# Twelve taps of a depthwise convolution as 32-column products over copies shifted by DMA

### Which function is being tuned?

```python
def _conv_mixer(h, w_in, dw, db, ln_g, ln_b, w_out):
    a, b, g = jnp.split(h @ w_in, 3, axis=-1)
    y = a * jax.nn.sigmoid(b)
    y = lax.conv_general_dilated(          # depthwise, 31 taps, padding 15 on either side
        y, dw[:, None, :].astype(y.dtype), window_strides=(1,),
        padding=[(CONV_WIDTH // 2, CONV_WIDTH // 2)],
        dimension_numbers=('NWC', 'WIO', 'NWC'),
        feature_group_count=BRANCH) + db
    y = jax.nn.silu(_layernorm(y, ln_g, ln_b)) * jax.nn.silu(g)
    return y @ w_out
...
h = _rms(x, norm_g[i]) * (1.0 + sc) + sh
x = x + gt * _conv_mixer(h, ...)           # then a pooling mixer, then attention, retention and a feed-forward part
```

### What does the change do?

The taps on TensorE go from four to twelve a channel block, those of VectorE from 26 to 18. For the twelve, sixteen DMAs of GpSimd a pair of blocks copy `ypad` into `spread`: the 32 channels of group g come four times, on partitions 32s, each shifted by s tokens. One product of 128 rows and 32 columns then sums four taps of 32 channels, and the four groups g write four groups of columns; three such sets make twelve taps. Their weights (`quad`) are built once by GpSimd at the start. VectorE adds up the first six blocks of `y_sb`, and of the squares, so that each mean takes three products. The low parts of tiles 4, 6 and 8 are made by VectorE. `conv_taps(j)` moves into the second tile of the next pair, between its high and its low products.

```diff
-PE_TAPS = (4, 4, 4, 4)
+QUADS = 3
+PE_TAPS = (4 * QUADS,) * 4
+FIRST_PE_TAP = CONV_W - 4 * QUADS
+SPREAD_W = T + 4 * (QUADS - 1)
+SPREAD_DMAS = 16
...
-DMA_LOW = tuple(range(N_CONV + 3, N_CONV + 12))
+DMA_LOW = tuple(N_CONV + i for i in (3, 5, 7, 9, 10, 11))
...
-            for i, n in enumerate(DMA_LOW):
-                pool.wait_ge(w_negated, i + 1)
+            pool.wait_ge(const_in_s, 16)
+            for k in range(KB):
+                dw = c_stage[:, C_QDW + 4 * QUADS * k:C_QDW + 4 * QUADS * (k + 1)].rearrange("p (i g) -> p i g", g=4)
+                nc.gpsimd.tensor_tensor(quad[k], c_stage[:, C_QEYE:C_QEYE + 32].unsqueeze(1).unsqueeze(1).broadcast_to([P, QUADS, 4, 32]),
+                                        dw.unsqueeze(3).broadcast_to([P, QUADS, 4, 32]), ALU.mult).then_inc(quads_built, 1)
+
+            def low_by_dma(n):
+
+                pool.wait_ge(w_negated, DMA_LOW.index(n) + 1)
                 pool.dma_start(w_lo[:, n % 2].bitcast(F32), w_raw[:, n % 2], accum_op=ALU.add).then_inc(lo_added[n % 2], 16)
+
+            def spread_y(j):
+
+                pool.wait_ge(y_ready, 2 * j + 2)
+                if j == 0:
+
+                    pool.wait_ge(consts_done, 1)
+                    pool.wait_ge(quads_built, KB)
+                else:
+                    pool.wait_ge(pe_taps_done, 2 * j)
+                for s in range(4):
+                    for g in range(4):
+                        t = FIRST_PE_TAP + s
+                        pool.dma_start(spread[32 * s:32 * s + 32, :, g, :], ypad[32 * g:32 * g + 32, :, t:t + SPREAD_W]).then_inc(y_spread, 16)
+
+            for j in range(4):
+                low_by_dma(N_CONV + 2 * j + 3)
+                spread_y(j)
+            low_by_dma(N_CONV + 10)
+            low_by_dma(N_CONV + 11)
...
-            def tile_lows_last(n, quarter, src_hi=h_hi, src_lo=h_lo):
+            def tile_lows_last(n, quarter, src_hi=h_hi, src_lo=h_lo, amid=None):
...
+                if amid is not None:
+                    amid()
                 split_done(pe, n)
...
+            def conv_stat():
+
+                pe.wait_ge(sq_added, 5)
+                pe.wait_ge(root_ready, 1)
+                nc.tensor.matmul(at_ps[:, STAT_BANK[1], :], mean_m[:, :], rs[:, :], start=True, stop=False, skip_group_check=True)
+                for k in (6, 7):
+                    pe.wait_ge(sq_ready, 8 + k + 1)
+                    nc.tensor.matmul(at_ps[:, STAT_BANK[1], :], mean_m[:, :], sq[:, k % SQ_RING, :], start=False, stop=(k == 7),
+                                     skip_group_check=True).then_inc(sq_used, 1)
...
             def conv_taps(j):
 
-                pe.wait_ge(y_ready, 2 * j + 2)
-                pe.wait_ge(diag_ready, 2 * j + 2)
+                pe.wait_ge(y_spread, 16 * SPREAD_DMAS * (j + 1))
+                pe.wait_ge(quads_built, KB)
                 if j:
 
                     pe.wait_ge(conv_step, CONV_BEFORE[j])
                 for m in range(2):
-                    for i in range(PE_TAPS[j]):
-                        t = CONV_W - PE_TAPS[j] + i
-                        last = nc.tensor.matmul(at_ps[:, 1 + m, :], diag[:, diag_at[j % 2] + PE_TAPS[j] * m + i, :],
-                                                ypad[:, m, t:t + T], start=(i == 0), stop=(i == PE_TAPS[j] - 1),
-                                                skip_group_check=True)
+                    for i in range(QUADS):
+                        for g in range(4):
+                            last = nc.tensor.matmul(at_ps[32 * g:32 * g + 32, 1 + m, :], quad[2 * j + m][:, i, g, :],
+                                                    spread[:, m, g, 4 * i:4 * i + T], start=(i == 0), stop=(i == QUADS - 1),
+                                                    skip_group_check=True)
                     last.then_inc(pe_taps_done, 1)
...
-            for j in range(1, 4):
-                for n in (N_CONV + 2 * j, N_CONV + 2 * j + 1):
-                    if n in DMA_LOW:
-                        tile_lows_last(n, mod_quarter)
-                    else:
-                        tile(n, n % 2, h_hi, h_lo, third_ready, quarter=mod_quarter)
-                conv_taps(j - 1)
-            tile_lows_last(N_CONV + 8, mod_quarter)
-            conv_taps(3)
-            tile_lows_last(N_CONV + 9, mod_quarter)
-            conv_sums(range(6))
-            tile_lows_last(N_CONV + 10, mod_quarter)
-            conv_sums(range(6, KB))
+            tile(N_CONV + 2, 0, h_hi, h_lo, third_ready, quarter=mod_quarter)
+            tile_lows_last(N_CONV + 3, mod_quarter, amid=lambda: conv_taps(0))
+            for j in range(2, 5):
+                tile_lows_last(N_CONV + 2 * j, mod_quarter)
+                tile_lows_last(N_CONV + 2 * j + 1, mod_quarter, amid=lambda j=j: conv_taps(j - 1))
+            conv_sums()
...
-            tile(N_CONV + 11, 1, h_hi, h_lo, quarter=square_all, every=2)
+            tile_lows_last(N_CONV + 10, conv_stat_third)
+            tile(N_CONV + 11, 1, h_hi, h_lo)
...
-            for j in range(3):
-                gate(j)
+            gate(0)
+            gate(1)
             for k in range(KB):
                 act.wait_ge(centred, k + 1)
                 squares(1, k, y_sb[:, k, :])
             inverse_root(1)
+            gate(2)
...
+            def add_y(j):
+
+                for k in range(2 * j, 2 * j + 2):
+                    if k == 1:
+                        nc.vector.tensor_tensor(rs[:, :], y_sb[:, 0, :], y_sb[:, 1, :], ALU.add).then_inc(y_added, 1)
+                    elif k > 1:
+                        dve.wait_ge(y_added, k - 1)
+                        nc.vector.tensor_tensor(rs[:, :], y_sb[:, k, :], rs[:, :], ALU.add).then_inc(y_added, 1)
+
             for j in range(4):
...
+                else:
+                    split(n + 2, n % 2)
                 done(n + 1)
...
                     dve.wait_ge(conv_step, CONV_BEFORE[j])
+                    dve.wait_ge(y_spread, 16 * SPREAD_DMAS * j)
...
+                add_y(j - 1)
                 convolve(j, 1, CONV_W - PE_TAPS[j])
...
-            dve.wait_ge(conv_summed, KB)
-            for k in range(KB):
-                nc.vector.tensor_tensor(y_sb[:, k, :], y_sb[:, k, :], at_ps[:, 0, :], ALU.subtract).then_inc(centred, 1)
-            done(N_CONV_OUT - 2)
-            split(N_CONV_OUT, N_CONV_OUT % 2)
+            dve.wait_ge(conv_summed, 1)
+            for j in range(4):
+                for k in (2 * j, 2 * j + 1):
+                    nc.vector.tensor_tensor(y_sb[:, k, :], y_sb[:, k, :], at_ps[:, 0, :], ALU.subtract).then_inc(centred, 1)
+                if j:
+                    add_squares(1, j - 1)
             root_there(1)
```

More of the change, by code:

```diff
@@ L246 @@
 C_SEL = C_POOL + 4 * 16
-N_CONST = C_SEL + 2 * MAX_SET
+C_QEYE = C_SEL + 2 * MAX_SET
+C_QDW = C_QEYE + 32
+N_CONST = C_QDW + KB * QUADS * 4
 O_SEL = 0
@@ L300, in build_program @@
         early_chunk = [mod_chunk[:, i] for i in range(CHUNK_RING)]
-        early_chunk += [place(f"early_chunk_{i}", var + (16 + 4 * i) * K, 2 * MOD_G, F32)[:, :].rearrange("p (k c) -> p k c", k=2)
-                        for i in range(2, 2 + EARLY_RING - CHUNK_RING)]
+        early_chunk += [place(f"early_chunk_{i}", var + (92 + 4 * i) * K, 2 * MOD_G, F32)[:, :].rearrange("p (k c) -> p k c", k=2)
+                        for i in range(EARLY_RING - CHUNK_RING)]
         csil = blocks(place("csil", v + 12 * K, KB * PAD_W, F32), PAD_W)
@@ L319, in build_program @@
         c_stage = place("c_stage", var + 8 * K, N_CONST, F32)
-        diag_at = (0, 2 * max(PE_TAPS[0], PE_TAPS[2]))
-        assert diag_at[1] + 2 * max(PE_TAPS[1], PE_TAPS[3]) <= 24
-        diag = blocks(place("diag", var + 12 * K, 24 * P, F32), P)
+        spread_at = var + (8 * (T + 2 * PAD) + 31) // 32 * 32
+        spread = place("spread", spread_at, 8 * SPREAD_W, F32)[:, :].rearrange("p (m g t) -> p m g t", m=2, g=4)
+        quad_at = [spread_at + 32 * SPREAD_W + 512 * QUADS * k for k in range(KB - 1)] + [v + 16 * K]
+        assert quad_at[-2] + 512 * QUADS <= v
+        quad = [place(f"quad_{k}", o, 128 * QUADS, F32)[:, :].rearrange("p (i g c) -> p i g c", i=QUADS, g=4) for k, o in enumerate(quad_at)]
         PW = T + 2 * POOL_PAD
@@ L426, in build_program @@
         first_tap = sem("first_tap")
-        diag_ready, pe_taps_done = sem("diag_ready"), sem("pe_taps_done")
-        conv_summed, centred = sem("conv_summed"), sem("centred")
+        quads_built, y_spread, pe_taps_done = sem("quads_built"), sem("y_spread"), sem("pe_taps_done")
+        y_added, conv_summed, centred = sem("y_added"), sem("conv_summed"), sem("centred")
         ln_t, ln_silu, ln_y = sem("ln_t"), sem("ln_silu"), sem("ln_y")
@@ L492, in split_done @@
                 engine.wait_ge(w_hi_done, n + 1)
-                engine.wait_ge(lo_added[n % 2], 16 * (DMA_LOW.index(n) // 2 + 1))
+                engine.wait_ge(lo_added[n % 2], 16 * len([i for i in DMA_LOW if i <= n and i % 2 == n % 2]))
             else:
@@ L688, in stat_of_half @@
```

(68 more changed lines are left out.)

### What does the profiler show before the change?

How to read it: one execution, slowest core, us unless ns; L and a number is a source line. 1 busy time by engine, 2 the same in 40 slices (tenths; PEclk the granted TensorE clock), 3 DMA queues, 4 the chain that set the end, 5 groups by cost and what they waited for, 6 DMA issues and landing times.

```text
span 818.7 us, 11403 instructions; the slowest of 8 cores (811.9 to 818.7 us)
## 1 busy us (share of the span) xinstructions
PE 794.8 (97%) x4796; PEld 596.7 (73%) x4796; DVE 475.8 (58%) x691; ACT 267.8 (33%) x373; POOL 38.4 (5%) x72
## 2 busy tenths in 40 slices
PE   5899999999999999999999999999999999999997
PEld 2576665667578888787899789888887787665554
DVE  0459999999787788956688554628244230220001
ACT  4136324442572553323335132422331013111101
POOL 0000000001001000110010011101000000000000
PEclk9999999999999999999999999999999999998887
DMA  8989968636507424584482999897756899999992
GB/s 249 301 301 268 283 201 256 180 103 145 162 29 250 162 90 167 182 280 154 132 286 79 325 338 299 271 319 242 246 198 209 268 329 340 341 346 342 334 315 84
DMA packets 34611, 192.58 MB, mean 235 GB/s; under 512 B 3840, under 2 KB 4096, under 8 KB 18176
## 3 DMA queue, kind: packets, MB, share of 16 engines
q1 hardware_dynamic: 24768, 151.74, 55.5%
q0 software_dynamic: 9360, 38.80, 16.7%
q10 hardware_dynamic: 432, 1.31, 0.4%
HBM read 182.13 MB, written 0.26 MB: 223 GB/s over the span
## 4 chain that ended last, share of the span: by engine, by line
PE 69%; DVE 21%; DMA 4%; ACT 3%; issue 2%; SPq 1%; DVEq 0%; ACTq 0%
PE ps L1021 19%; DVE y_sb L1891 17%; PE ps L626 9%; PE ps L628 8%; PE ps L627 8%; PE ps L669 7%; PE ps L676 4%; DMA gs_sb<-mod_stream 2%; DMA y_sb<-mod_stream 2%; PE at_ps L1181 2%; PE at_ps L988 1%; PE at_ps L1113 1%; PE at_ps L1127 1%; PE at_ps L1101 1%; PE at_ps L1141 1%
## 5 line engine op out<-in xcount | busy, mean ns | idle before, releaser
L1891 DVE SCALAR_TENSOR_TENSOR y_sb<-ypad,cols,y_sb 128x512 f32<-128x512 f32 x208 | 138.2, 748 | 1.4 <-ACT y_sb L1423 1.4
L626 PE MATMUL ps<-h_hi,w_hi 128*128 128x512 f32 (+1 forms) x304 | 115.3, 379 | 2.5 <-DVE h_lo L1817 1.7
L628 PE MATMUL ps<-h_hi,w_lo 128*128 128x512 f32 (+1 forms) x304 | 110.4, 363 | 0.0
L627 PE MATMUL ps<-h_lo,w_hi 128*128 128x512 f32 (+1 forms) x304 | 110.3, 363 | 0.0
L669 PE MATMUL ps<-h_hi,w_hi 128*128 128x512 f32 x240 | 97.2, 405 | 0.0
L669 PE MATMUL ps<-h_lo,w_hi 128*128 128x512 f32 x240 | 93.7, 390 | 0.0
L1021 PE MATMUL ps<-w_raw,h_own 128*64 128x256 f32 x736 | 91.0, 405 | 0.8 <-DVE h_own L2071 0.8
L1021 PEld LDWEIGHTS ps<-w_raw,h_own 128*64 128x64 f32 x736 | 53.7, 144 | 32.3 <-issue 3.1
L1552 ACT ACTIVATE y_copy<-ps 128x256 f32<-128x256 f32 x35 | 13.4, 384 | 175.9 <-PE ps L1021 175.9
L626 PEld LDWEIGHTS ps<-h_hi,w_hi 128*128 128x128 f32 x304 | 57.5, 189 | 16.9 <-issue 6.1
L1280 ACT ACTIVATE w_hi<-w_raw 128x2048 fp32r<-128x2048 f32 x28 | 53.4, 1909 | 41.7 <-PE ps L628 33.5
(11 more groups left out here) (266 smaller groups left out, 1250.1 us busy)
## 6 DMA issues: line engine op xcount, KB each, us to landing
w_raw<-w_stream SPq DMA_DIRECT2D x119, 1024.0 KB, 10.9
mod_chunk<-mod_stream POOLq DMA_DIRECT2D x56, 512.0 KB, 6.9
w_lo<-w_raw POOLq DMA_DIRECT2D x9, 1024.0 KB, 9.6
mod_chunk<-mod_stream SPq DMA_DIRECT2D x15, 512.0 KB, 5.5
early_chunk<-mod_stream SPq DMA_DIRECT2D x9, 512.0 KB, 7.5
y_sb<-mod_stream SPq DMA_DIRECT2D x8, 512.0 KB, 13.8
gs_sb<-mod_stream SPq DMA_DIRECT2D x8, 512.0 KB, 18.1
w_raw<-w_stream SPq DMA_DIRECT2D x6, 512.0 KB, 19.8
```

The source lines that it names most:

```text
L626: nc.tensor.matmul(out_ap, a_hi, b_hi, start=start, stop=False, skip_group_check=True)
L627: nc.tensor.matmul(out_ap, a_hi, b_lo, start=False, stop=False, skip_group_check=True)
L628: last = nc.tensor.matmul(out_ap, a_lo, b_hi, start=False, stop=stop, skip_group_check=True)
L1891: nc.vector.scalar_tensor_tensor(y_sb[:, k, :], src[:, t:t + T], cols[:, w + t:w + t + 1], y_sb[:, k, :], ALU.mult, ALU.add).then_inc(conv ...
```

### How long did it take before?

| what | value |
|---|---|
| time, median of three | 821.1 us |
| the profiled execution: span of its slowest core | 818.7 us |
| span of the eight cores | 811.9 to 818.7 us |
| busy TensorE (PE) | 794.8 us (97%) |
| busy VectorE (DVE) | 475.8 us (58%) |
| busy ScalarE (ACT) | 267.8 us (33%) |
| GpSimd (POOL) | 38.4 us (5%) |
| chain that ended last | PE 69%, DVE 21%, DMA 4%, ACT 3% |
| granted TensorE clock, 60 to 330 us | 1.00 |

### What happened to the run time?

Run time went up by 4.1%.

The changed kernel takes 857.0 us (median) beside 821.9 us of the kernel before, measured alongside: ratio 1.0414, 95% interval 1.0386 to 1.0442. It is about 35 us slower; the forecast was 811 us.

What follows compares the result with a forecast made beforehand. It took full TensorE to bound the conv stage: 14 to 16 us shed, some 4 us of new waits against it, a microsecond or two back, net about 10 us less. It predicted 811 us, range 800 to 828.

Steps and rivals of the forecast that it cites:

- TensorE is full in the conv stage, so only what it sheds counts: Conv stage: of VectorE's 10.4 us a pair saved little counts by itself; TensorE, full with tiles and taps, decides.
- TensorE sheds 14 to 16 us: Conv stage: taps fall 5 to 7 us from 28.9, the two means 9 us from 7.3 and 7.1.
- The sixteen copies take 16 to 21 us from `ypad` to landing: Conv stage, each pair: DMAs of 2.1 MB, about 19 us to hide them, waits 0 to 2 us, some 4 in all.
- The strongest way to the other side: Conv stage: DMAs take about 27 us, waits 8 us a pair, 32 against 15 saved, 838 us; slower overall given 0.21.
- The chain behind the last pair (means, root, gated product) gives another microsecond or two back: End of the conv stage: means, root and gated product behind the last pair save another microsecond or two.
- The later stages move up as they are: After the conv stage: later stages simply start earlier, unchanged, with net about 10 us less.

### Why was the prediction wrong?

The main cause of the slowdown is that TensorE, which was full before, waits 42.6 us for the shifted copies (16.1, 11.7, 8.5 and 6.3 us, one wait a pair of channel blocks) and then runs at half clock for a while after each wait. With the copies left out and all the rest of the change kept, the kernel took 807.2 us, beside 857.0 with them and 821.1 before.

- *TensorE is full in the conv stage, so only what it sheds counts.* Right. VectorE had 64 taps less and merely waited longer for TensorE (16.1 us in the first pair); with the copies left out the kernel gained 13.9 us, about what TensorE shed.
- *TensorE sheds 14 to 16 us (taps 28.9 to 22 to 24 us, two means from 14.4 to 5.4).* Right as work at full clock. Without the copies the taps took 21.5 us, a little under the forecast. In the changed kernel the two means took 5.9 us instead of 14.4. That is 15.9 us shed, of which 13.9 showed in the time. With the copies in place the taps took 30.4 us, by the clock.
- *The sixteen copies take 16 to 21 us from `ypad` to landing, TensorE has about 19 us to hide them in, so it waits 0 to 2 us a pair.* This is the step that failed. From `ypad` to the taps it took 35.1, 33.3, 29.7 and 23.0 us, and TensorE waited 16.1, 11.7, 8.5 and 6.3. The time to hide in was about right: 19.0 us in the first pair (35.1 - 16.1), 17 to 22 in the others. The landing was sized from one row, 9.6 us for a 1 MB DMA over 128 partitions. That row fits the 1 MB low part of a weight tile, which the forecast had counted ahead of the copies: in the first pair 11.6 us passed from `ypad` to the first copy packet, 3.1 of them a wait for ScalarE's negated copy that the forecast left out. What it leaves for the sixteen copies, 6 to 11 us, was the mis-sized term: their packets ran for 22.9 us. Two runs show what they cost. With the same bytes in the same packet size copied over all 128 partitions by four DMAs, the packets took 161 ns instead of 295, the first pair's copies ran for 14.5 us, and the kernel took 819.2 us with the low part still ahead. With the copies issued ahead of the low part, and nothing else changed, the kernel took 822.6 us, and the first pair's taps started 22.5 us after `ypad` instead of 35.1. Either remedy brings most of the copying under the time to hide in (12.9 and 12.1 us of waits left), so each alone gives back 34 to 38 of the 49.8 us that the copies cost, and the two gains can't be added.
- *The strongest way to the other side was copies of 27 us, 32 us of waiting, 838 us.* The right mechanism, undersized. It also left out what a wait does to the clock: in the changed kernel the granted clock was 0.50 from 90 to 106 us, the later part of the first wait and most of the taps behind it, where the kernel before had 1.00 throughout the stage. With the waits filled by products that nobody reads, the clock stayed at 1.00, the taps took 21.4 us instead of 30.4, and the kernel 847.5 us instead of 857.0.
- *The chain behind the last pair (means, root, gated product) gives another microsecond or two back.* TensorE waited 1.0 us in it, as before. The 2 us between 15.9 shed and 13.9 gained could be this term; no run shows it by itself.
- *The later stages move up as they are.* They did move with the conv stage: 573 us of the profiled span before, 570 after.

The sum from the measured terms: 42.6 us of waits and 9.6 of clock, less 13.9 of work saved, is 38 us; the measured loss is 35. The conv stage alone, in the profiled executions, grew by 38 us, and the rest was 3 us shorter.

On the 32 partitions the Trainium skill, page "SBUF — State Buffer", section "Door 1: The DMA port swizzle", says that DMA bandwidth depends on how many of 16 ports the partitions reach, and that partitions 0 to 31 reach eight of them. The ratio of the packets here, 295 to 161 ns, agrees with half the ports. That it is the ports, and not the number of copies or their crossing between partitions, no run here shows by itself; packets of the first of the sixteen copies still took 161 to 175 ns in pairs 1 to 3. On the other queue's packets, 159 to 272 ns, the Trainium skill's page "DMA: Bandwidth & Descriptors", section "Issuing engines are not separate DMA queues", says that DMAs of all issuing engines end up on the same 16 engines and interleave. The trace agrees: from 79 to 101 us of the changed kernel the packets of the hardware queue took 51.9% of the 16 engines' time and those of GpSimd's queue 43.1%.

Not tried: both remedies together, four copies of 32 partitions or sixteen over 128 (which would part the number of copies from their partitions), low parts of those tiles on VectorE, and fewer copied bytes.

### What carries over to other kernels?

When a change puts a DMA between two steps of a full engine, size it from the moment its source is ready to its last packet: what waits first in its issuing program, what lies ahead of it in its queue, and into how many copies of how many partitions it is cut; a 1 MB row over 128 partitions says nothing about sixteen copies of 32. Issue the urgent DMA ahead of the one with slack: here two swapped lines were worth 34 us. And count a hole on TensorE as more than its length: four holes of 42.6 us in sum cost 9.6 us more in clock here.

### What did the runs show of the hardware?

- Four 32-column products over 128 rows and 512 float32 columns, in four groups of columns, take 0.90 us together (21.5 us for 24 sets), as much as one product of 128 columns (28.9 us for 32, 0.90). The groups do run at once.
- Sixteen copies between SBUF partitions, each confined to 32 source and 32 target partitions and issued back to back, took 262 to 309 ns a packet of 4,160 bytes (median by pair), beside 161 to 179 for four copies over 128 partitions. They lengthened the packets of loads running beside them from 159 to about 250 to 270 ns (4,096 bytes) and from 309 to about 450 (8,192 bytes), with the sixteen DMA engines shown busy in both cases. A full DMA row doesn't mean full bandwidth: 160 to 325 GB/s in one case, 300 to 425 in the other. The first of the sixteen, ahead of the others, still had packets of 161 to 175 ns in pairs 1 to 3 (366 in pair 4).
- The clock after a short wait can go either way. A wait of 3.5 us ahead of the taps left the granted clock at 1.00 and the taps at 5.36 us (copies issued first, first pair); one of 2.2 us was followed by a granted clock of 0.50 from 133 to 136 us and taps of 7.06 us (copies over 128 partitions, second pair). The waits of 4.2 to 16.1 us in these kernels were all followed by slow taps, 7.06 to 8.29 us.
